# First projection of a diffusion layer: accumulating six of eight channel chunks before the last modulation weights land

### Which function is being tuned?

```python
def ada_modulation(cond, w_ada, b_ada):
    m = jax.nn.silu(cond) @ w_ada + b_ada
    return jnp.split(m[:, None, :], 6, axis=-1)

def trunk_layer(x, cond, lp, layer_idx, rope, k_ctx, v_ctx):
    ...
    shift1, scale1, gate1, shift2, scale2, gate2 = ada_modulation(cond, w_ada, b_ada)

    h = rmsnorm(x, n1) * (1 + scale1) + shift1
    proj = h @ w_in
    xf, q, k, v = jnp.split(proj, [D_FOURIER, D_FOURIER + D_QK, D_FOURIER + 2 * D_QK], axis=-1)
    q = rmsnorm(q.reshape(B, S, N_DIFF_HEADS, 2, DIFF_HEAD_DIM), qg).transpose(0, 2, 1, 3, 4)
    k = rmsnorm(k.reshape(B, S, N_DIFF_HEADS, 2, DIFF_HEAD_DIM), kg).transpose(0, 2, 1, 3, 4)
    ...
    # attention, Fourier mixing, output projection, then a gated channel mixer
```

### Which lines change?

The pieces of w_ada are loaded in pairs, one of scale1 and one of shift1 for the same quarter of the channels, and the half of w_in's first slot that units 0 to 3 use is put ahead of the last pair. Each quarter of the modulation is finished by itself, and hT's chunks of that quarter, of blocks 2 and 0, follow it. After the third quarter TensorE accumulates chunks 0 to 5 of units 0 to 3 in their four banks; after the fourth it adds chunks 6 and 7 unit by unit, and then goes on as before. Units 4 and 5 get banks 6 and 7, and unit 4 waits until the modulation has left them; later units go round banks 0, 1, 2 and 4. The squares and the normalising of block 1 are done at later units, and its load is put behind one half of w_in's second slot. The two tables of the Fourier part, dftc and dftp, are still loaded on another queue when all eight w_ada pieces have been multiplied. The diff is cut to these parts; functions that only moved are left out.

```diff
--- before.py
+++ after.py
@@ -260,22 +260,32 @@
 
             return order.index((8 + hh, 2))
 
-        pj_banks = (2, 4, 0, 1)
+        pj_banks = (2, 4, 0, 1, 6, 7)
+
+        def pj_bank(u):
+
+            return pj_banks[u] if u < 6 else (0, 1, 2, 4)[(u - 6) % 4]
+
+        def bank_user(u):
+
+            return max([v for v in range(u) if pj_bank(v) == pj_bank(u)] + [-1])
+
         first_unit = [min(u for u in range(NU) if order[u][1] == b) for b in n1_blocks]
         h_dve = [(0, 2, 3, 5, 6), (0, 2, 3, 5, 6), tuple(range(8))]
         h_act = [(1, 4, 7), (1, 4, 7), ()]
 
         def h_count(parts, i, k):
 
-            return sum(len(p) for p in parts[:i]) + sum(1 for c_ in parts[i] if c_ <= k)
+            made = [(b_, c_) for q in range(4) for b_ in range(2) for c_ in parts[b_] if c_ // 2 == q] + [(2, c_) for c_ in parts[2]]
+            return 1 + max(n for n, (b_, c_) in enumerate(made) if b_ == i and c_ <= k)
 
         def ss1_bank(i):
 
             return (0, 1, 6)[i]
 
-        sq1_at = [(2, 0, 5), (2, 1, 6), (2, 2, 7), (2, 3, 7)]
+        sq1_at = [(2, 0, 6), (2, 1, 7), (2, 2, 7), (2, 3, 7)]
         rstd1_at = {8: 2}
-        xn1_at = {8: (2, 0, 1), 9: (2, 1, 2), 10: (2, 2, 3), 11: (2, 3, 4)}
+        xn1_at = {8: (2, 0, 1), 9: (2, 1, 2), 11: (2, 2, 3), 12: (2, 3, 4)}
 
 
         T_UH, T_U, T_POS, T_PR = 18, 19, (24, 26), 28
@@ -480,18 +490,19 @@
 
 
         def pe_program(h):
-            def ada_part(j, slots, landed, bk):
-                for qq in range(4):
-                    h.wait_ge(landed[qq], 16)
+            def ada_columns(q):
+                if q > 0:
+                    h.wait_ge(ada_ev, 2 * q)
+                for slot, bk in ((q, 6), (4 + q, 7)):
+                    h.wait_ge(d_wa0[slot], 16)
                     for c2 in range(2):
-                        c = 2 * qq + c2
                         for k in range(8):
-                            ins = h.matmul(bank(bk, 2, 2 * c), slots[qq][:, k, c2 * 128:(c2 + 1) * 128], sT[:, k, :], start=(k == 0), stop=(k == 7))
+                            ins = h.matmul(bank(bk, 2, 2 * (2 * q + c2)), wa0[slot][:, k, c2 * 128:(c2 + 1) * 128], sT[:, k, :], start=(k == 0), stop=(k == 7))
                     ins.then_inc(ada_mm, 1)
 
             def sumsq1(i, q):
-                if i == 2:
-                    h.wait_ge(ada_ev, 2)
+                if i == 2 and q == 0:
+                    h.wait_ge(xf_cp, 1)
                 h.wait_ge(sq1_ok, 4 * i + q + 1)
                 for k in (2 * q, 2 * q + 1):
                     ins = h.matmul(bank(ss1_bank(i)), ones_bf, sq1[:, k, :], start=(k == 0), stop=(k == 7))
@@ -502,9 +513,29 @@
             for i in range(2):
                 for q in range(4):
                     sumsq1(i, q)
-            ada_part(1, wa0[0:4], d_wa0[0:4], 6)
-            ada_part(0, wa0[4:8], d_wa0[4:8], 7)
-
+
+            def project_columns(u, k0, k1):
+                m, b = order[u]
+                g, mc = m // 4, m % 4
+                for k in range(k0, k1):
+                    if u in first_unit:
+                        i = first_unit.index(u)
+                        if k in h_dve[i]:
+                            h.wait_ge(h_d, h_count(h_dve, i, k))
+                        else:
+                            h.wait_ge(h_a, h_count(h_act, i, k))
+                    ins = h.matmul(bank(pj_bank(u)), win_slots[g][:, k, mc * 128:(mc + 1) * 128], hT[:, k, b * 512:(b + 1) * 512],
+                                   start=(k == 0), stop=(k == 7))
+                return ins
+
+            for q in range(4):
+                ada_columns(q)
+                if q == 2:
+                    h.wait_ge(d_win[0], 16)
+                    h.wait_ge(ln1_ok, 2)
+                if 2 <= q < 3:
+                    for u in range(4):
+                        project_columns(u, 0 if q == 2 else 2 * q, 2 * q + 2)
 
             def project(u):
                 m, b = order[u]
@@ -514,22 +545,14 @@
                     h.wait_ge(d_win0b, 16)
                 if g == 1 and mc >= 2:
                     h.wait_ge(d_win1b, 16)
-                if u == 0:
-                    h.wait_ge(ln1_ok, 2)
-                if u >= 4 and order[u - 4][0] < 2:
-                    h.wait_ge(xf_cp, xf_no[u - 4] + 1)
-                if u >= 4 and order[u - 4][0] >= 2:
-                    h.wait_ge(qn_ok, qk_no[u - 4] + 1)
-                for k in range(8):
-                    if u in first_unit:
-                        i = first_unit.index(u)
-                        if k in h_dve[i]:
-                            h.wait_ge(h_d, h_count(h_dve, i, k))
-                        else:
-                            h.wait_ge(h_a, h_count(h_act, i, k))
-                    ins = h.matmul(bank(pj_banks[u % 4]), win_slots[g][:, k, mc * 128:(mc + 1) * 128], hT[:, k, b * 512:(b + 1) * 512],
-                                   start=(k == 0), stop=(k == 7))
-                ins.then_inc(pj_mm, 1)
+                v = bank_user(u)
+                if v >= 0 and order[v][0] < 2:
+                    h.wait_ge(xf_cp, xf_no[v] + 1)
+                if v >= 0 and order[v][0] >= 2:
+                    h.wait_ge(qn_ok, qk_no[v] + 1)
+                if u == 4:
+                    h.wait_ge(ada_ev, 8)
+                project_columns(u, 6 if u < 4 else 0, 8).then_inc(pj_mm, 1)
 
             def mean_square(u):
                 v = qk_no[u]
@@ -909,9 +932,9 @@
             def h_on_act(i, q0, q1):
                 b = n1_blocks[i]
                 cnd = 0 if b < 2 else 1
-                if i == 0:
-                    h.wait_ge(s_G, 1)
-                    h.wait_ge(ada_ev, 2)
+                if h_act[i]:
+                    h.wait_ge(s_G, q0 + 1)
+                    h.wait_ge(ada_ev, 2 * q0 + 2)
                 for k in h_act[i]:
                     if q0 <= k // 2 < q1:
                         h.wait_ge(xn_ok, 4 * i + k // 2 + 1)
@@ -922,20 +945,21 @@
                 for q in range(4):
                     square_x(i, q)
                 rstd_of(i)
+            for q in range(4):
+                h_on_act(0, q, q + 1)
+                h_on_act(1, q, q + 1)
             h.wait_ge(s_pre, 5)
             h.activation(out=lam_t[:, 2:4], in_=lam_t[:, 0:2], func=AF.Exp).then_inc(s_cexp, 1)
-            h_on_act(0, 0, 4)
-            h_on_act(1, 0, 4)
 
...
@@ -1098,6 +1122,49 @@
             h.wait_ge(s_pre, 2)
             h.tensor_tensor(out=sT[:].rearrange("p k c -> p c k"), in0=cond.rearrange("p (c k) -> p c k", c=2),
                             in1=tmp16[:, 2, :].rearrange("p (c k) -> p c k", c=2), op=ALU.mult).then_inc(s_pre, 1)
+
+
+            def ada_mods(q):
+                for j, bk in ((1, 6), (0, 7)):
+                    h.wait_ge(ada_mm, 2 * q + (1 if j == 1 else 2))
+                    h.tensor_tensor(out=mods[:, j, 2 * q:2 * q + 2, :], in0=bank(bk, 4, 4 * q).rearrange("p (c t) -> p c t", t=2),
+                                    in1=vec[:, V_BADA + j * 8 + 2 * q:V_BADA + j * 8 + 2 * q + 2].unsqueeze(2).to_broadcast([128, 2, 2]), op=ALU.add).then_inc(ada_ev, 1)
+                h.wait_ge(ada_ev, 2 * q + 2)
+                h.scalar_tensor_tensor(out=G1[:, 2 * q:2 * q + 2, :], in0=mods[:, 1, 2 * q:2 * q + 2, :], scalar=1.0,
+                                       in1=vec[:, V_N1 + 2 * q:V_N1 + 2 * q + 2].unsqueeze(2).to_broadcast([128, 2, 2]),
+                                       op0=ALU.add, op1=ALU.mult).then_inc(s_G, 1)
...
+            norm1(0, 0, 4)
+            norm1(1, 0, 4)
+            for q in range(4):
+                ada_mods(q)
+                h.wait_ge(s_G, q + 1)
+                h_on_dve(0, q)
+                h_on_dve(1, q)
             h.wait_ge(s_pre, 3)
             h.wait_ge(d_lamb, 16)
             lv = lamb.rearrange("p (a c b) -> p a c b", a=2, c=2)
@@ -1109,48 +1176,6 @@
...
-            def ada_mods(g, j):
-
-                h.wait_ge(ada_mm, 4 * g + 4)
-                h.tensor_tensor(out=mods[:, j, :, :], in0=bank(6 + g, 16).rearrange("p (c t) -> p c t", t=2),
-                                in1=vec[:, V_BADA + j * 8:V_BADA + j * 8 + 8].unsqueeze(2).to_broadcast([128, 8, 2]), op=ALU.add).then_inc(ada_ev, 1)
...
-            norm1(0, 0, 4)
-            norm1(1, 0, 4)
-            ada_mods(0, 1)
-            scale_of(G1, 1, V_N1, 1)
-            ada_mods(1, 0)
-            h.wait_ge(s_G, 1)
-            h.wait_ge(ada_ev, 2)
-            for i in range(2):
-                for q in range(4):
-                    h_on_dve(i, q)
             h.memset(xr[:, :, 0:1], 0.0).then_inc(xr_ok, 1)
             h.wait_ge(ada_mm, 8)
             h.memset(V_own[:, :, :, 128:129], 1.0).then_inc(s_ones, 1)
@@ -1412,14 +1437,14 @@
                 h.dma_start(out=x[0][:, 2 * q:2 * q + 2, :], in_=xT[:, 0, 2 * q:2 * q + 2, :]).then_inc(d_x[0][q], 16)
             for qq in range(4):
                 h.dma_start(out=wa0[qq], in_=w_ada[4 + qq]).then_inc(d_wa0[qq], 16)
-            for qq in range(4):
```

(40 more changed lines are left out.)

### What did one profiled run look like?

How to read it: one execution, slowest core, us unless ns; L and a number is a source line. 1 busy time by engine, 2 the same in 40 slices (tenths; PEclk the granted TensorE clock), 3 DMA queues, 4 the chain that set the end, 5 groups by cost and what they waited for, 6 DMA issues and landing times.

```text
span 749.9 us, 13879 instructions; the slowest of 8 cores (741.0 to 749.9 us)
## 1 busy us (share of the span) xinstructions
PE 682.9 (91%) x4810; PEld 350.7 (47%) x4810; DVE 383.9 (51%) x704; ACT 353.9 (47%) x462; POOL 137.0 (18%) x186
## 2 busy tenths in 40 slices
PE   1429799999888899999999999999999999999998
PEld 0114344455466566667644444444444444444443
DVE  0352746566557876565687755545655545111111
ACT  2427636456797998989656433233233332000000
POOL 6002225355511122221131001011110000000000
PEclk9959999999998999999999999999999999999999
DMA  8999912613199243251339502333323222311111
GB/s 224 165 192 222 188 52 39 97 36 127 43 163 218 59 86 58 41 104 30 114 53 171 101 9 49 57 56 57 44 43 55 39 39 39 94 57 57 57 56 57
DMA packets 29603, 64.69 MB, mean 86 GB/s; under 512 B 5344, under 2 KB 12896, under 8 KB 28384
## 3 DMA queue, kind: packets, MB, share of 16 engines
q0 software_dynamic: 20640, 50.34, 37.5%
q1 hardware_dynamic: 8896, 13.46, 5.3%
HBM read 93.15 MB, written 9.44 MB: 137 GB/s over the span
## 4 chain that ended last, share of the span: by engine, by line
PE 77%; DVE 8%; DMA 6%; issue 4%; ACT 3%; POOL 1%; DVEq 0%; ACTq 0%; POOLq 0%
PE ps_all L885 15%; PE ps_all L836 14%; PE ps_all L847 14%; PE ps_all L737 9%; PE ps_all L530 8%; DMA arena<-w_ada 6%; PE ps_all L716 5%; PE ps_all L632 3%; PE ps_all L795 2%; PE ps_all L700 2%; PE ps_all L630 2%; ACT arena L1034 1%; DVE arena L1317 1%; DVE arena L1141 1%; PE ps_all L539 1%
## 5 line engine op out<-in xcount | busy, mean ns | idle before, releaser
L1034 ACT ACTIVATE arena<-ps_all 128x1024 bf16<-128x1024 f32 x156 | 148.7, 1043 | 14.5 <-PE ps_all L717 13.7
L885 PE MATMUL ps_all<-arena 128*128 128x512 bf16 x528 | 114.1, 379 | 0.0
L847 PE MATMUL ps_all<-arena 128*128 128x512 bf16 x504 | 112.4, 379 | 0.8 <-DVE arena L1389 0.8
L836 PE MATMUL ps_all<-arena 128*128 128x512 bf16 x504 | 112.4, 379 | 0.7 <-DVE arena L1330 0.7
L737 PE MATMUL ps_all<-arena 128*128 128x129 bf16 x1248 | 92.1, 223 | 2.8 <-DVE arena L1239 1.5
L530 PE MATMUL ps_all<-arena 128*128 128x512 bf16 x336 | 82.6, 392 | 4.9 <-DVE arena L1141 4.9
L737 PEld LDWEIGHTS ps_all<-arena 128*128 128x128 bf16 x1248 | 73.6, 99 | 26.0 <-issue 24.5
L885 PEld LDWEIGHTS ps_all<-arena 128*128 128x128 bf16 x528 | 51.6, 98 | 62.4 <-issue 0.3
L847 PEld LDWEIGHTS ps_all<-arena 128*128 128x128 bf16 x504 | 49.2, 98 | 60.5 <-issue 1.2
L836 PEld LDWEIGHTS ps_all<-arena 128*128 128x128 bf16 x504 | 49.3, 98 | 60.4 <-issue 1.2
L1088 ACT ACTIVATE arena<-arena 128x1536 f32<-128x1536 f32 (+1 forms) x22 | 31.3, 1425 | 84.8 <-DVE arena L1392 76.0
(11 more groups left out here) (156 smaller groups left out, 818.8 us busy)
## 6 DMA issues: line engine op xcount, KB each, us to landing
arena<-w_ada POOLq DMA_DIRECT2D x24, 512.0 KB, 19.2
arena<-xT POOLq DMA_DIRECT2D x3, 2048.0 KB, 10.4
yT<-arena SPq DMA_DIRECT2D x24, 256.0 KB, 2.0
arena<-w_gate POOLq DMA_DIRECT2D x22, 256.0 KB, 4.3
arena<-w_up POOLq DMA_DIRECT2D x22, 256.0 KB, 5.0
arena<-w_down POOLq DMA_DIRECT2D x8, 704.0 KB, 8.2
arena<-xT POOLq DMA_DIRECT2D x8, 512.0 KB, 36.5
arena<-w_in POOLq DMA_DIRECT2D x3, 1024.0 KB, 36.2
```

Source lines behind the costliest of these rows:

```text
L836: ins = h.matmul(bank(ffn_bank(f, b)), wg(f)[:, k, :], hT[:, k, b * 512:(b + 1) * 512], start=(k == 0), stop=(k == 7))
L847: ins = h.matmul(bank(ffn_bank(f, 3 + b)), wu(f)[:, k, :], hT[:, k, b * 512:(b + 1) * 512], start=(k == 0), stop=(k == 7))
L885: ins = h.matmul(bank(down_bank(j)), wd[d_][:, f, :], uT[:, f, b * 512:(b + 1) * 512], start=(f == 0), stop=(f == NFC - 1))
L1034: h.activation(out=E.rearrange("p c n -> p (c n)"), in_=ps_all[:, pr[0] * 512: pr[0] * 512 + 1024], func=AF.Exp, scale=0.125).then_inc(e_o ...
```

### How fast was the old version?

| | |
|---|---|
| median time | 751.15 us |
| time of the profiled execution | 750.98 us |
| its span (slowest core; all: 741.0 to 749.9) | 749.9 us |
| TensorE busy | 682.9 us, 91% |
| VectorE busy | 383.9 us, 51% |
| ScalarE busy | 353.9 us, 47% |
| GpSimd busy | 137.0 us, 18% |
| chain that ended last: TensorE, VectorE, DMA | 77%, 8%, 6% |

### What did the forecast say?

The prediction took the transfers to bound the stretch before unit 0. It summed 2.5 us there and 1.5 us at the later stall to 4 us off 751.15: 747.0 us, range 742.8 to 750.3.

### What happened to the run time?

About level: a run takes 0.29% less time than it did.

The changed kernel takes 749.48 us (median of 18 runs, 747.74 to 752.24) beside 751.73 us for the kernel before on the same chips: a ratio of 0.9971, 95% interval 0.9960 to 0.9982, or 2.2 us less. It is faster, by about half of what was forecast.

The account below looks back on a forecast made before the run.

Parts of the forecast that it names:

- the first projection units: Units 0 to 3, 45 to 76 us: unit 0 complete near 55.5 us instead of 58.1, a gain of 2.5 us.
- a later stall: TensorE's 3.07 us wait before a matmul at 92.56 us, with a slow clock behind it: to shrink by 1 to 2 us.
- The 24 matmuls: Chunks 0 to 5 of units 0 to 3, run while the last two pieces land: some 7 us, ending near 53.
- strongest way to slower: Early matmuls at half clock delay the last modulation, and block 1's later load stalls ScalarE: 753.5 us; chance of slower 0.08.
- the lead: TensorE's gain at unit 0, 2.5 us, said to survive through units 1 to 3.
- ScalarE paces the units behind: Units 1 to 3: ScalarE needs 1.9 us for each, so most of what TensorE saves there waits for ScalarE.
- Block 1's squares: Block 1 of x lands behind another w_in half; its last squares, before at 75.7 us, hold the gain to about 2.5 us.
- Everything behind is a chain and shifts: After the stall at 92.56 us, the rest of the kernel was to move earlier by the time gained, with no further term.
- The reading of the first wait: TensorE's wait before unit 0 at 54.39 us was for the ninth transfer, half of w_in's first slot; DVE was ready near 50.5.

### Why was the prediction right in side and wrong in size?

The forecast was 4 us less, 747.0 us; the change took off 2.2 us. The side, and the range from 742.8 to 750.3 us, held. The size did not: 2.5 us of the gain were put at the first projection units and 1.5 us at a later stall. In the traces the later stall gave 1.5 us, and the first units gave 0.9 us, of which 0.3 us was left when block 1's squares were summed. That the side held is in part luck: the main gain is that of a small edit in the order of VectorE's program, which the forecast named only beside two others.

**The main cause of the gain is the order of VectorE's program; the early accumulation alone does not carry it.** The change also moved the third and fourth quarter of block 1's normalising one unit later. With this one line edited in the kernel before, and nothing else, the kernel took 0.9980 of its time (1.5 us less). With the line turned back in the changed kernel the ratio was 0.9997 (0.9984 to 1.0010): the gain was gone. Taking out the early accumulation instead removed it in the time as well, though only a part of it in the stages; that stays open below. GpSimd casts each q or k unit before TensorE rotates it, and TensorE's two waits for these casts fell from 1.61 and 3.07 us to 0.82 and 2.69 us, and they were 0.81 to 0.86 and 2.65 to 2.70 us on every core of all six profiled executions that had the line. That is 1.2 us. The first cast took 1.41 us before, beside a VectorE product of two SBUF operands, and takes 0.61 us since VectorE does a product from PSUM at that time. The second cast's input comes 1.0 us sooner, as only one quarter of the normalising stands ahead of it instead of two, and 0.8 us of that is lost again since this cast now has the SBUF product beside it. That the overlap lengthens a cast is read from the traces: in the 64 core traces of all eight kernels the 64 casts of this stretch that overlap such a product took 1.41 us and the other 128 took 0.61 us; no run took the overlap away by itself.

The matmuls of the unit behind the second wait add less than they seem to. Behind 3.03 to 3.08 us of waiting unit 15's eight matmuls ran slowly in 16 of 16 core traces (3.45 us for the eight on the slowest core before, instead of 1.89), behind 2.65 to 2.70 us in 32 of 48. From the logarithm of block 1's mean square to unit 16, the first that reads block 1, the cores took 22.4 to 22.8 us before, and 20.0 us (five cores) or 21.2 to 21.7 us (three) after. But the cores with the fast matmuls then wait 0.76 us for the next cast, and one unit later all eight lie at 25.8 to 26.4 us, against 27.2 to 27.6 us before.

**The first projection units: the step that failed.** The forecast said that unit 0 would be complete 2.5 us earlier, since 24 of 32 matmuls are done when the last modulation comes. Measured from the landing of the last of the nine transfers, unit 0 was evicted 4.0 us after it before the change and 5.0 us after it (medians): later, not earlier. Three sizes were off.

- The 24 matmuls were put at 7 us (the rows it went by give 5.64 + 1.89 = 7.5 us), ending near 53 us. On the slowest core they took 8 us, to 55.24, because until 53.1 us they ran one in 0.43 us, at half rate, and the half of w_in landed at 46.9 us instead of 46.
- The last modulation was not to wait for them long. The last two w_ada pieces were there at 53.3 us on that core, but their columns stood behind the 24 matmuls in TensorE's program until 55.24 us, 1.9 us. That is what the forecast had named as its strongest way to slower, matmuls at half clock that delay the last modulation; it came true so far, and cost the lead at unit 0 without making the kernel slower. With the columns moved ahead of unit 3's six matmuls, unit 0 came 1.2 us earlier after the first projection matmul (9.75 us instead of 10.96), which shows that the order on TensorE, and not the transfer, delayed the modulation.
- From those columns to unit 0's eviction 2.5 us were allowed; it took 3.45 us (55.24 to 58.69 us), for the columns, three small VectorE operations, two chunks on VectorE and ScalarE and the last matmuls in a row.

**ScalarE paces the units behind: right.** From unit 0's to unit 4's eviction it took 8.2 us before and 6.35 after (medians), as units 1 to 3 need only two more matmuls each and ScalarE runs its chain without waiting. So the 1 us lost at unit 0 turned into a gain at unit 4, 0.9 us of the 2.5 us that were counted as a lead. All kernels with the same code up to there agree: 10.96 us from the ninth landing to unit 4 as the mean of three of them, 11.98 us as that of the two with the old start. With the early accumulation taken out it was 12.03 us.

**Block 1's squares: right in kind, too small.** The forecast let them hold the gain to 2.5 us. In fact only 0.3 us of a gain was left at that point, since one more square stands behind unit 7's copy. With the squares put back the stretch to the logarithm shortened by 0.5 to 0.8 us on four cores and was longer on three (11.55, 12.34 and 14.28 us against a median of 10.65), which waited 1.50, 3.59 and 2.62 us for block 1's transfer; the ratio was 0.9984. What the earlier square gives on some cores, the later landing of block 1 takes on others. In the changed kernel itself ScalarE waited for block 1 on three cores, 1.8 us in all on the one with the longest stretch (12.63 us).

**The later stall: right in size, but the banks had no part.** The forecast put 1 to 2 us on it, for the wider spread of the normalising, two more banks and the slow matmuls behind the stall together. It was 2.2 us up to unit 16 and 1.5 us up to unit 17, of which the two waits are 1.2 us. With four banks the ratio was 0.9959 and unit 4 came 0.1 us later after unit 0.

**"Everything behind is a chain and shifts": not borne out.** From unit 17 to the end the cores took 643.9 us before and 645.0 us after (means), and 644.9 to 646.1 us in the five other kernels with the changed start, against 643.7 us in the one other with the old start. The cause was not looked for.

**The reading of the first wait was right.** The trace put TensorE's 4.88 us before unit 0 down to VectorE, whose first chunk had long been ready; the half of w_in landed at 54.0 us on that core, and the first matmul followed at 54.39.

**What stays open.** Without the early accumulation the changed kernel took 1.0006 of the time before, 2.6 us more than with it, though it kept the reordered line; the stages show 0.8 us of this up to unit 17. So in the time either edit alone, taken out of the changed kernel, takes the whole gain with it, and the two don't simply add: the line gives 1.5 us in the kernel before, where nothing is accumulated early, and nothing in the changed start without it. No run put the early accumulation into the kernel before by itself.

### What carries over to other kernels?

Work that is moved forward into a wait is in the way of whatever ends the wait: ask where in the engine's own program the awaited step now stands, and keep back a piece of the moved work to fill the latency that follows. When a change carries several edits, look first at the later waits that a reordered side engine sets; here one reordered line gave 1.5 us alone, in part by ending an overlap of a GpSimd cast with a VectorE product of two SBUF operands, and the restructured start without it 0.2 us. Carry such a comparison past the point of interest: of the 2.2 us gained up to unit 16, 0.7 us was gone one unit later. Where cores start at different times, compare lengths between events of one core: the stretch before unit 16 repeated within 0.4 us on eight cores whose absolute times there lay 6 us apart.

### What did the hardware show?

The early matmuls start at the slow rate, and the granted clock recorded for them is not always the slow one. Weight loads of the changed kernel on core 5 (start, duration, idle before):

```profile
48.51 0.15 PEld L527 LDWEIGHTS ps_all<-arena 128*128 128x128 bf16 x1 [0.28 <-issue]
48.94 0.15 PEld L527 LDWEIGHTS ps_all<-arena 128*128 128x128 bf16 x1 [0.28 <-issue]
```

They follow each other at 0.43 us, as in the kernel before at a granted clock of 0.50 (1.2 GHz), and not at the 0.216 us of a full-rate unit (eight in 1.73 us). The busy times of that stretch, with the granted clock as the third number from the end:

```profile
47.00:51.00 4.00, 3.73 (x9) 1.37 (x10) 0.00 (x0) 0.00 (x0) 0.00 (x0) 1.00 1.06 152
```

The record says 1.00 for this core and for two others, and 0.50 for five cores between 44 and 48 us, at the same pace. The Trainium skill, "TensorE: Matmul & The Clock Gate", section "Wait — 56ns, not 53.3ns?", gives 426.7 ns from start to start for 512 columns at 1.2 GHz and 215.7 ns at 2.4 GHz; the two paces here agree. Its section "Seeing it yourself" calls the recorded clock events unreliable, which these three cores bear out: the spacing of the weight loads is the surer reading.

A wait 0.4 us shorter went with more than its own length: 16 of 16 core traces had slow matmuls behind some 3.07 us, and 32 of 48 behind some 2.70 us. They cost 1.2 to 1.6 us at the next unit, of which 0.1 to 0.6 us was left one unit later, as the fast cores waited for the next cast.

Of a GpSimd operation and a VectorE product of two SBUF operands that overlap, the one that began first kept its length. All 64 casts that began inside such a product ended 0.47 us after it did, 1.41 us long instead of 0.61, and the product stayed at 1.2 us. All 48 products of this stretch that began inside GpSimd's TENSOR_TENSOR took 2.2 us instead of 1.2.
